# First loads of a hybrid decoder layer: new order, query and key weights side by side, fewer warm-up multiplications

## The edit

The query and key columns of one head are put side by side in a new DRAM tensor `w_qk` on the host, so one transfer brings them instead of two. GpSimd issues the q/k weights of head 0 once tile 1 has landed, the v weights right behind, and the gate weights once tile 4 has landed (before: all three at once at the start). SyncE issues tile 1 ahead of the constants, tile 4 and the constant d16 once the q/k weights have landed, and tiles 5 to 8 once the v weights have. The constant d16 gets a semaphore of its own. The warm-up multiplications go from 5 x 30 to 30 + 3 x 12 + 16.

```diff
@@ _tables
-        val[i] += 32 if name[0] == "qk" else 16
+        val[i] += 16
@@ build_program
+    w_qk = din("w_qk", [H, D, 2 * DK])
@@ pe_program
-        if due(d_cst, 48):
-            eng.wait_ge(d_cst, 48)
+        if due(d_cst, 32):
+            eng.wait_ge(d_cst, 32)
         for i in range(4):
-            warm(30)
+            warm(30 if i == 0 else 12)
             if i >= 2:
                 if due(xt_ev, i - 1):
                     eng.wait_ge(xt_ev, i - 1)
             xn_t(i, 6 + i % 2)
-        warm(30)
+        warm(16)
         qk_pair(0, 0)
@@ dve_program (its first wait likewise 48 -> 32), chunk 1 of each head
                 if due(so_full, 16 * h):
                     eng.wait_ge(so_full, 16 * h)
+                if due(d_d16, 16):
+                    eng.wait_ge(d_d16, 16)
@@ pool_program
-            load_w(("qk", h), [(w_in[:, C_Q + h * DK:C_Q + (h + 1) * DK], 0, 8), (w_in[:, C_K + h * DK:C_K + (h + 1) * DK], 256, 8)])
+            load_w(("qk", h), [(w_qk[h, :, :], 0, 8)])
...
+        if due(d_x[1], 16):
+            eng.wait_ge(d_x[1], 16)
         load_q(0)
         load_v(0)
-        load_g(0)
         if due(mh_ok, 2):
             eng.wait_ge(mh_ok, 2)
-        if due(d_cst, 48):
-            eng.wait_ge(d_cst, 48)
-        for i in range(XAHEAD):
+        if due(d_cst, 32):
+            eng.wait_ge(d_cst, 32)
+        for i in range(4):
+            rstd(i, trow(i), i % 4, eps0, x_sq, x_ve, x_rs)
+        if due(d_x[4], 16):
+            eng.wait_ge(d_x[4], 16)
+        load_g(0)
+        for i in range(4, XAHEAD):
             rstd(i, trow(i), i % 4, eps0, x_sq, x_ve, x_rs)
@@ sp_program
         x_load(0)
+        x_load(1)
         eng.dma_start(out=ident[:], in_=c_ident[:, :]).then_inc(d_cst, 16)
         eng.dma_start(out=cst[:], in_=c_cst[:, :]).then_inc(d_cst, 16)
-        eng.dma_start(out=d16[:], in_=c_d16[:, :]).then_inc(d_cst, 16)
-        x_load(1)
         bcast(gmix, g_mix, d_gmix)
         for i in range(2, 4):
             x_load(i)
         cs_load(0)
-        if due(d_x[3], 16):
-            eng.wait_ge(d_x[3], 16)
-        for i in range(4, NXB):
+        iq, vq = SLOT["qk", 0]
+        if due(d_w[iq], vq):
+            eng.wait_ge(d_w[iq], vq)
+        x_load(4)
+        eng.dma_start(out=d16[:], in_=c_d16[:, :]).then_inc(d_d16, 16)
+        iv, vv = SLOT["v", 0]
+        if due(d_w[iv], vv):
+            eng.wait_ge(d_w[iv], vv)
+        for i in range(5, NXB):
             x_load(i)
         st_load(0)
@@ kernel
+        "w_qk": np.ascontiguousarray(np.asarray(inputs["w_in"], f32)[0][:, 0:2 * H * DK].reshape(D, 2, H, DK).transpose(2, 0, 1, 3).reshape(H, D, 2 * DK)),
```

More of the change, by code:

```diff
@@ L218, in build_program @@
     d_w = [sem("d_w%d" % i) for i in range(6)]
-    d_cst = sem("d_cst"); d_gmix = sem("d_gmix"); d_x = [sem("d_x%d" % i) for i in range(NXB)]; d_cs = sem("d_cs")
+    d_cst = sem("d_cst"); d_d16 = sem("d_d16"); d_gmix = sem("d_gmix"); d_x = [sem("d_x%d" % i) for i in range(NXB)]; d_cs = sem("d_cs")
     d_si = [sem("d_si%d" % i) for i in range(3)]; d_so = [sem("d_so%d" % i) for i in range(3)]; d_rsp = sem("d_rsp")
```

## What the kernel has to compute

```python
def hybrid_layer(x, ret_state0, pos, norm_mix_g, w_in, ...):
    xn = rms_norm(x, norm_mix_g)
    z = xn @ w_in                       # (., 1024) @ (1024, 10240)
    q, k, v, g, gu, gv, a_ret, a_gm = jnp.split(z, SPLIT_IDX, axis=-1)
    q = rotary(q.reshape(B, T, 4, 256), pos)
    k = rotary(k.reshape(B, T, 4, 256), pos) * 256 ** -0.5
    o, new_state = retention(q, k, v.reshape(B, T, 4, 512), ret_state0)   # chunks of 128
    o = head_rms(o).reshape(B, T, 2048)
    branch_ret = (silu(g) * o) @ w_ret_o
    ...                                 # gated MLP branch, merge
    h = x + m @ w_o
    ...                                 # SwiGLU, hidden 2816, and a last rms_norm
```

## The kernel as it stood

| | before |
|---|---|
| time, median of 3 (lowest, highest) | 1523.85 us (1522.31, 1524.2) |
| the profiled execution: its own time | 1520.62 us |
| its span on the slowest core; all cores | 1519.1 us; 1510.3 to 1519.1 us |
| PE busy | 1447.5 us, 95% |
| DVE, ACT, POOL busy | 706.7, 528.8, 219.0 us |
| chain that ended last: PE, DVE, ACT, DMA, issue | 85, 4, 3, 3, 3% |
| PE waits: L319 for a weight transfer; L419 for a constant | 5.8 us; 9.7 us |
| granted clock in 10-20, 20-30, 30-44, 44-60, 60-80 us | 0.80, 0.85, 0.86, 0.82, 0.99 |

### One profiled run, no edit

How to read it: one execution, slowest core, us unless ns; L and a number is a source line. 1 busy time by engine, 2 the same in 40 slices (tenths; PEclk the granted TensorE clock), 3 DMA queues, 4 the chain that set the end, 5 groups by cost and what they waited for, 6 DMA issues and landing times.

```text
span 1519.1 us, 23558 instructions; the slowest of 8 cores (1510.3 to 1519.1 us)
## 1 busy us (share of the span) xinstructions
PE 1447.5 (95%) x7987; PEld 739.8 (49%) x8110; DVE 706.7 (47%) x854; ACT 528.8 (35%) x925; POOL 219.0 (14%) x443
## 2 busy tenths in 40 slices
PE   5799999999999999999999799999999999999997
PEld 4344444444444445555455455555554555455543
DVE  2566767766766751111266644464224212322256
ACT  2476455465555461111344411244110111011123
POOL 2222122222212120000233300011000000000011
PEclk9899999999999999999999999999999999999999
DMA  9599689879868977050310263344061232130013
GB/s 199 126 239 216 174 196 217 194 181 221 213 175 198 218 193 118 8 76 1 57 29 1 27 114 56 57 139 84 7 105 18 39 56 39 17 56 1 0 72 153
DMA packets 136853, 163.07 MB, mean 107 GB/s; under 512 B 39264, under 2 KB 94944, under 8 KB 136736
## 3 DMA queue, kind: packets, MB, share of 16 engines
q1 hardware_dynamic: 85248, 114.89, 27.6%
q0 software_dynamic: 51488, 46.66, 21.4%
HBM read 155.63 MB, written 44.17 MB: 132 GB/s over the span
## 4 chain that ended last, share of the span: by engine, by line
PE 85%; DVE 4%; issue 3%; ACT 3%; DMA 3%; POOL 1%; DVEq 0%; ACTq 0%; POOLq 0%; another core or an unknown queue 0%
PE PS L319 12%; PE PS L721 11%; PE PS L710 10%; PE PS L706 10%; PE PS L391 7%; PE PS L312 7%; PE PS L662 4%; PE PS L379 4%; PE PS L625 4%; PE PS L566 3%; PE PS L619 3%; PE PS L580 3%; DMA W<-w_in 3%; PE PS L485 2%; PE PS L479 1%
## 5 line engine op out<-in xcount | busy, mean ns | idle before, releaser
L319 PE MATMUL PS<-W,XT 128*128 128x512 bf16 (+1 forms) x1048 | 251.6, 380 | 9.6 <-DMA W<-w_in 5.8
L993 ACT ACTIVATE TM<-PS 128x384 f32<-128x384 f32 (+2 forms) x110 | 56.7, 515 | 346.2 <-PE PS L706 284.8
L1300 DVE TENSOR_TENSOR MT<-PS,TM 128x384 bf16<-128x384 f32 (+2 forms) x110 | 64.7, 588 | 238.9 <-PE PS L710 235.1
L710 PE MATMUL PS<-XT,W 128*128 128x384 bf16 (+2 forms) x880 | 171.5, 338 | 0.0
L706 PE MATMUL PS<-XT,W 128*128 128x384 bf16 (+2 forms) x858 | 166.8, 337 | 1.8 <-ACT XT L981 0.6
L721 PE MATMUL PS<-W,MT 128*128 128x512 bf16 (+1 forms) x734 | 161.5, 379 | 0.7
L319 PEld LDWEIGHTS PS<-W,XT 128*128 128x128 bf16 (+1 forms) x1088 | 100.0, 97 | 122.2 <-issue 15.7
L312 PE MATMUL PS<-XT,W 128*128 128x384 bf16 (+2 forms) x639 | 119.8, 341 | 3.5 <-DVE MT L1053 2.1
L710 PEld LDWEIGHTS PS<-XT,W 128*128 128x128 bf16 x880 | 86.1, 98 | 67.4
L706 PEld LDWEIGHTS PS<-XT,W 128*128 128x128 bf16 x880 | 85.9, 98 | 67.8 <-issue 1.0
L391 PE MATMUL PS<-GT,W 128*128 128x384 bf16 (+2 forms) x640 | 118.2, 338 | 0.0
(11 more groups left out here) (124 smaller groups left out, 1840.0 us busy)
## 6 DMA issues: line engine op xcount, KB each, us to landing
MT<-st_in SPq DMA_DIRECT2D x64, 512.0 KB, 6.0
rss<-MT SPq DMA_DIRECT2D x64, 512.0 KB, 4.5
W<-w_in POOLq DMA_DIRECT2D x16, 1024.0 KB, 12.2
W<-w_ffn_in POOLq DMA_DIRECT2D x10, 1024.0 KB, 12.1
GT<-xp SPq DMA_DIRECT2D x16, 512.0 KB, 12.8
TM<-xp SPq DMA_DIRECT2D x16, 512.0 KB, 3.5
yp<-TM SPq DMA_DIRECT2D x16, 512.0 KB, 2.7
TM<-cs SPq DMA_DIRECT2D x12, 384.0 KB, 5.2
```

What stands on the lines that cost most here:

```text
L319: ins = eng.matmul(PS[0:e - a, bank, :], XT[:, kc, a:e], w[:, kc, :], start=(kc == 0), stop=(kc == 7))
L710: ins = eng.matmul(PS[:, pr[1], 0:e - a], w[:, kc, (fl % 4) * 128:(fl % 4 + 1) * 128], XT[:, kc, a:e], start=(kc == 0), stop=(kc == 7))
L1300: TT(out=MT[:, un[2], a:e], in0=PS[:, pr[1], 0:e - a], in1=SL[gi % 3][:, 0:e - a], op=ALU.mult).then_inc(f_done, 1)
```

## Timing with the edit

About level: a run takes 0.2% less time than it did.

| | before | after |
|---|---|---|
| time, median of 34 runs each | 1523.61 us | 1520.3 us |
| ratio after / before, 95% interval | | 0.998, [0.9974, 0.9986] |
| span of the mean core / of the latest core, averaged over timed runs | 1517.5 / 1521.5 us (27 runs) | 1514.5 / 1518.6 us (30 runs) |
| the profiled execution: its own time | 1520.62 us | 1520.19 us |
| its spans of the 8 cores (mean) | 1510.3 to 1519.1 us (1514.3) | 1513.4 to 1518.7 us (1515.4) |

The kernel became 3.3 us faster where 12 us was forecast. In some executions of either kernel the cores of one die run at a lower granted clock and take longer; the ratios and the averaged spans leave these out. The 27 runs of the kernel before with spans were taken beside the experiments. The gain is on all cores: the mean core and the latest one both end about 3 us earlier.

What follows compares the result with a forecast made beforehand. The prediction took PE's opening wait for value weights as the bound: values start about 12.5 us earlier, and the gain should reach the end. Its sum was 1523.85 - 12 = 1512 us, range 1506.5 to 1518.

Steps and rivals of the forecast that it cites:

- What bounds the opening: Opening: PE stands until the value weights are in; the chain of waits puts that on one transfer, 3.54 to 43.3 us.
- forecast at 30 to 32 us: Value weights' landing: 25 us of queue ahead, plus 2 us of start and some idle at the two new waits.
- not 12.5: Values' multiplications, begun at 43.77 us before, were to start about 12.5 us earlier.
- near 20: Opening: q/k weights in near 20 us, so the 8 us of q/k work end near 29 us.
- the 41 us of queue time that "matches 43.3": Queue before: tiles, gains, angles 18.6 us, q, k, v and gate weights 21 us, one state 1.8 us.
- "Gate weights and tiles 5 to 8 (14 us of queue) land near 46 us": After the value weights: the gate's first use moves from 61.55 to about 49 us, with little slack left.
- "q/k (7 us)": Queue ahead of the value weights: q/k weights counted as 7 us of the 25 us.
- fewer warm-ups may lose what the clock gives back: Opening: values' first rows at better speed may give 1 us; fewer warm-ups and slow projections cost it again.
- The rival named for slower: Opening: gated transfers run serially with idle queue; v near 40 us, gate weights near 60 us; 1527 us; slower 0.05.

## Afterwards

### Why the prediction missed by 8 us

The prediction was 1512 us, and 1520.3 us was measured, outside the range. The direction was right, the size was not. The main cause: the new order makes the gate weights wait for tile 4, and tiles 5 and 6 wait for the value weights, and PE loses at these two what it wins at the values. With both waits taken out the kernel took 1513.62 us, ratio to before 0.9934.

What bounds the opening was read rightly from the slowest core: PE stands for the value weights (5.84 us before, 39.72 us of transfer in the chain of waits). Held back behind tiles 1 to 3, gains and angles, q/k weights and tile 4, the value weights were forecast at 30 to 32 us and landed by 32.6 us; the values start at 34.45 instead of 43.77 us on the slowest core. That is 9.3 us, not 12.5, since the second q/k product ran for 4.55 instead of 2.87 us at the low clock (granted 0.50 in 31 to 33 us), and the q/k weights came at 24.7 us rather than near 20. The forecast took this one core for all. On the other seven the wait before was 0.35 to 2.61 us, and the mean of the cores gained 6.3 us in the traces. There was some luck too: the 41 us of queue time that "matches 43.3" contain the gate weights (7 us), which landed at 56.3 us, so that match did not test the sum.

The step that failed is the next one: "Gate weights and tiles 5 to 8 (14 us of queue) land near 46 us", so that the gate's first use moves to about 49 us with a little slack. The gate weights landed at 57.45 us and PE waited 6.11 us for them. Two terms were missing. The queue idles behind the two new waits: from 31 to 35 us the DMA engines are 4% busy on the slowest core, because the value weights and tile 4 land together near 32.5 us and nothing had been issued behind them. And the 14 us left out other transfers: the first two states, tiles 9 and 10 and the next angles (2.4 MB, at 3.65 us per MB 8.7 us) were already free to go and were issued by 38.42 us. An estimate with both terms: flow from 35 us, 14.3 us for four tiles and the gate weights, and 8.7 us for the rest make 58 us; 57.45 was measured. Each term was also taken out by itself. With the gate weights issued right behind the value weights the idle stretch was gone and no core waited for them. With the states, tiles 8 to 10 and angles held back instead, the idle stretch stayed, but the gate weights had landed by 49.24 us on the slowest core, and again no core waited for them.

A second wait was not seen at all. ACT works in the order of its program, and its squares of tiles 5 and 6 stand ahead of its copies of values and keys for PE. With those tiles issued only behind the value weights, ACT waits for a tile and PE for ACT: up to 4.90 us ahead of the first output product in the kernel after. In the traces the mean core takes 8.7 us from the values to the first output product where it took 6.5 us before, and from there to the second gate product 16.4 us where it took 12.2 us. So of 6.4 us lost, 2.2 us go with the second wait and 4.2 us with the gate weights.

Once the gate weights alone were issued at once, the second wait took most of the gain: the first of these two stretches grew to 10.6 us while the other went back to 12.8 us, and the ratio to before was 0.9969. With tiles 5 and 6 issued beside tile 4 as well, both waits were all but gone (6.9 and 13.2 us), and the kernel took 1513.62 us, close to the forecast 1512. That accounts for 6 to 7 us of the 8. Tiles 5 and 6 early without the early gate weights was not tried.

By the traces the second gate product starts at 58.7 us on the mean of the cores before and at 58.8 us after, as if nothing were gained. But the trace of before is of a quick execution (1520.62 us; the lowest of 34 timed runs is 1521.07 us). Over the timed runs the mean core became 3.0 us faster (1517.5 to 1514.5 us) and the latest core 2.9 us. So the 3.3 us are a gain on every core and not one of spread between them; at which wait an ordinary execution of the kernel before loses the 3 us more is not shown, as there is one trace of it.

The layout was given no term of its own, only "q/k (7 us)" in the sum. With the query and key weights side by side and the order and warm-ups of before, the kernel took 1516.34 us, ratio 0.9958, more of a gain than the whole change. The mean core became 5 us faster over the timed runs and the latest 7 us. In its trace the value weights land at 36.5 us on the mean of the cores against 39.7 us, just as the q/k products end: the wait for them is gone on seven cores and 0.30 us on the eighth, and on the slowest core PE does not fall to the low clock behind it, while all other transfers keep their order. That is 2.4 us of the gain at the second gate product; the rest is not seen in these two traces, and why one transfer of long rows lands earlier was not tested. In the new order the layout is worth little: without it the changed kernel had 0.999 [0.998, 1.0], with it 0.998 [0.9974, 0.9986].

That fewer warm-ups may lose what the clock gives back was foreseen, and it is small: with all of them back the ratio was 0.997 [0.996, 0.9979] against 0.998 [0.9974, 0.9986], 1 to 2 us, with intervals that overlap. About 1 us that cores spend behind the second gate product in the trace after (1456.6 against 1455.6 us on the mean) is left unexplained.

The rival named for slower, that gated transfers run one behind another with an idle queue between and gate weights near 60 us, described half of what happened (57.45 us); it had the value weights near 40 us as well, and they landed by 32.6. The forecast gave it 0.05 and no term in the sum, though its idle queue does not depend on late value weights.

The Trainium skill, "DMA: Bandwidth & Descriptors", section "Issuing engines are not separate DMA queues", says that transfers of the sync, scalar and gpsimd paths run on the same 16 engines and interleave. The trace agrees: GpSimd's gate weights, issued at 32.91 us, took 24.54 us among the transfers that SyncE issued between 32.59 and 38.42 us.

The Trainium skill, the same page, section "Anatomy of one DMA — SWDGE (gpsimd) path", puts about 2 us of fixed cost on a transfer of GpSimd's path, most of it the receipt before the semaphore rises. The trace goes that way: the DMA engines fall to 28% busy in 29 to 31 us and to 4% from 31 us on, while SyncE's wait for the value weights ends at 32.59 us; no row separates the receipt from the rest.

### What to carry to other kernels

A wait read on one core of one execution is not the wait of every core: look at the same row on all of them, and at the spans of many runs, before forecasting that the gain is as long as the wait. When a load is moved forward by making others wait for it, work out when each of the held-back ones is first needed, and count everything that may be issued in the meantime, not only the transfers in the diff. A wait for a landing leaves the queue empty from the last data until the next issue's data flow: hold a transfer back on something that lands well before the queue runs dry, or queue it right behind. Look at in-order engines too: a tile that is not urgent for PE can stand ahead of a copy that is.

### What the runs showed that was not expected

- Two transfers of 512 KB each became one of 1024 KB with rows twice as long: the same bytes, 4160 packets fewer over the span, the value weights landed 3.2 us earlier and their first product started 2.2 us earlier on the mean of the cores (37.8 against 39.9 us), and the whole kernel was 0.42% faster [0.28, 0.55], when nothing else was changed.
- The cores differ by up to 9 us in when the same loads have landed: the second gate product starts between 55.1 and 64.1 us in one execution before; with the layout alone between 55.3 and 58.5 us. With PE at its work from there on, that spread stands unchanged in the spans (1510.3 to 1519.1 us). Over the timed runs the latest core ends 4.1 us behind the mean one before and after the change, 2.2 us with the layout alone, and 2.0 us with gate weights and tiles 5 and 6 early.
- The transfers have stalls that the total of bytes does not show: on the slowest core the same bytes are all but through by 55 us without the two waits, and at 55 to 58 us still flow at 0.78 with them.
